# Projecting a memory's keys and values head by head between the expert pairs

## The edit

The third block's memory weights are laid out by head, eight heads of keys and values per kind (two layers of four), and stand at the end of the stream. Each of the 16 expert pairs now also projects one head, keys and values in turn: GpSimd's queue loads its 0.52 MB of weights, VectorE multiplies them by the norm's gains and later scales the product into a buffer, and GpSimd's queue stores it (0.13 MB) in `kept_d` in device memory. The eight half-units leave each third-block layer, which loads its keys and values back from `kept_d` instead. The memory source lies in `H` during the pairs. The expert homes change places: the first transfers go to other regions, the third home (`A`) serves as a slot for two late chunks of the second block, and the first homes' transfers are issued at other points. Cut to its core:

```diff
+def by_head(w):
+    return w.reshape(KT, P, 4, P).transpose(1, 2, 0, 3).reshape(1, P, CH)
...
-        out += [columns(g("mem_wkv")), w[::-1] if l == "l0" else w, columns(g("mem_wq")), rows(g("mem_wo"))]
+        out += [w[::-1] if l == "l0" else w, columns(g("mem_wq")), rows(g("mem_wo"))]
         out += [up_pairs(g("ffn2_wg"), g("ffn2_wu")), rows_22(g("ffn2_wd"))]
+    out += [by_head(half) for l in ("l0", "l1") for half in np.split(f(f"{l}_mem_wkv_3"), 2, 1)]
...
+        WEIGHT_PLACES = (0, 1, 4, 2, 3)
+        W = [WEIGHTS[:, s * CH:(s + 1) * CH] for s in WEIGHT_PLACES]
...
+        W.append(A[:, 0:CH])
+        A_SLOT = SLOTS
...
-        MEM = {"l0": A[:, 12 * T:20 * T], "l1": A[:, 16 * T:24 * T]}
+        MEMORY_WEIGHTS = small[:, SMALL["w_pool"][0]:SMALL["w_lr_up"][1]]
+        MEMORY_HEAD = [RSTD_X[:, :], V[:, 2516:2516 + T]]
...
-        HOMES = [A[:, :], WEIGHTS[:, 2 * CH:4 * CH], WEIGHTS[:, 0:2 * CH], WEIGHTS[:, 4 * CH:6 * CH]]
+        HOMES = [WEIGHTS[:, 2 * CH:4 * CH], WEIGHTS[:, 0:2 * CH], A[:, :], WEIGHTS[:, 4 * CH:6 * CH]]
...
-        late_order = [2, 3, 0, 1, 4]
-        loads_early = [sum(1 for c in range(MOE_FIRST) if c % PRE_SLOTS == s) if s < PRE_SLOTS else 0 for s in range(SLOTS)]
-        PAIR_FILLS = [4, 3, 3, 3]
+        late_order, late_freed = [3, 4, 0, 1, 2], [3, 3, 2, 2, 0]
+        early_slots = [c % PRE_SLOTS for c in range(MOE_FIRST - 4)] + [A_SLOT, 2, A_SLOT, 2]
+        loads_early = [early_slots.count(s) for s in range(SLOTS)]
+        MEMORY = (1, -1)
...
+        kept_d = nc.dram_tensor("memory_heads", (PAIRS, P, T), F32, kind="Internal").ap()
+        def memory_weights(i):
+            return stream[n_chunks + 2 * (i // 8) + i % 2][:, i % 8 // 2 * 1024:(i % 8 // 2 + 1) * 1024]
...
-            def layer_memory_half(l, n, bank=None):
-                u, second = n // 2, n % 2
-                key = (f"{l}_mem_k", u) if u < 2 else (f"{l}_mem_v", u - 2)
-                if not second:
-                    memory_used[0] = next_chunk() if u % 2 == 0 else memory_used[0]
-                    ring_bank(key) if bank is None else banks.begin(pe, key, bank)
-                w, (b, _) = memory_used[0], banks.of[key]
-                for j in range(KT):
-                    if u < 2:
-                        if n == 0:
-                            pe.wait_ge(sem("mem_scaled"), {"l0": 0, "l1": KT}[l] + j + 1)
-                        col = (2 * u + second) * P
-                        ins = mm(PS[b][:, second * T:(second + 1) * T], w[:, j * 512 + col:j * 512 + col + P], tile(MEM[l], j),
-                                 j == 0, j == KT - 1, True)
-                    elif j // 4 == second:
-                        ins = mm(PS[b][:, :], tile(MEM[l], j)[:, (u - 2) * P:(u - 1) * P], w[:, j * 512:(j + 1) * 512],
-                                 j == 0, j == KT - 1, True)
-                if second:
-                    ins.then_inc(banks.filled[b], 1)
-                    if u == 1:
-                        end_chunk()
-                    if u == 3:
-                        end_kept()
-                if n == 6:
-                    keep_back()
...
+                def memory_head():
+                    pe.wait_ge(sem("memory_scaled"), i + 1)
+                    ps = begin(MEMORY)
+                    of = lambda k: MEMORY_WEIGHTS[:, k * P:(k + 1) * P]
+                    for t in range(2 if p else 1):
+                        for k in range(KT):
+                            if p:
+                                ins = pe.matmul(ps[:, t * P:(t + 1) * P], tile(H, k)[:, t * P:(t + 1) * P], of(k),
+                                                start=k == 0, stop=k == KT - 1)
+                            else:
+                                ins = pe.matmul(ps[:, 0:T], of(k), tile(H, k), start=k == 0, stop=k == KT - 1)
+                    ins.then_inc(L.filled[MEMORY[0]], 1)
+                if L.memory and not first:
+                    memory_head()
...
                     release(spread(first))
+                    if first:
+                        pe.wait_ge(sem("memory_source_loaded"), 16)
+                        memory_head()
...
-                        for n in {0: (0, 1), 1: (2,), 5: ()}.get(i, (i + 2,)):
-                            layer_memory_half(l, n, bank=4 if n == 6 else None)
                         if 1 <= i <= 4:
                             hh = i - 1
                             b = banks.begin(pe, ("diff", "turned", hh), 6)
                             pe.wait_ge(sem("diff_probs"), hh + 1)
                             turn_probs(b, ex(2 * hh), True).then_inc(banks.filled[b], 1)
-                            if i == 1:
-                                layer_memory_half(l, 3)
...
-                        if p < 7:
-                            layer_memory_half(l, p, bank=7 if p < 2 else 4)
-                        elif p > 7:
+                        if p > 7:
...
+            def memory_scaled(i, two):
+                weights = MEMORY_WEIGHTS.rearrange("p (k n) -> p k n", k=KT)
+                gains = S("mem_gains")[:, bass.ds(two * 8, 8)]
+                dve.wait_ge(sem("memory_weights_loaded"), i * 16 + 16)
+                dve.tensor_tensor(weights, weights, gains.unsqueeze(2).broadcast_to([P, KT, P]), ALU.mult
+                                  ).then_inc(sem("memory_scaled"), 1)
+            def memory_head(i, two, p, first):
+                ps = PS[MEMORY[0]]
+                first_lots.wait_filled(dve, i, MEMORY)
+                if not first:
+                    dve.wait_ge(sem(("memory_keys_stored", "memory_values_stored")[p]), two * 16)
+                if p:
+                    by_token = lambda ap: ap.rearrange("p (t n) -> p t n", t=2)
+                    factors = RSTD_M[:, T:T + 2].unsqueeze(2).broadcast_to([P, 2, P])
+                    ins = dve.tensor_tensor(by_token(MEMORY_HEAD[p]), by_token(ps[:, 0:T]), factors, ALU.mult)
+                else:
+                    ins = dve.tensor_tensor(MEMORY_HEAD[p], ps[:, 0:T], FACTOR_M, ALU.mult)
+                ins.then_inc(first_lots.emptied[MEMORY[0]], 1)
...
+            banks.wait_emptied(sp, ("v2", "common", 0))
+            first_home(0)
+            for c in range(MOE_FIRST - 7, MOE_FIRST - 4):
+                early(c, c - PRE_SLOTS + 1)
+            sp.wait_ge(released, MOE_FIRST - 6)
+            first_home(2, 1, sem("home2_begun"))
+            banks.wait_filled(sp, ("sb", "out", 7))
+            load(before + MOE_FIRST - 4, A_SLOT, W[A_SLOT][:, :])
+            sp.wait_ge(released, MOE_FIRST - 5)
+            first_home(1)
+            for c in range(MOE_FIRST - 3, MOE_FIRST):
+                early(c, c - 1)
+            sp.wait_ge(released, MOE_FIRST - 1)
+            first_home(2, 0)
+            banks.wait_filled(sp, ("mem2_o", 3))
+            first_home(3)
+            for n in range(MOE_HOMES, 2 * MOE_CHUNKS):
...
+            banks.wait_filled(pool, ("w_pool", 1))
+            pool.dma_start(MEMORY_WEIGHTS, memory_weights(0)).then_inc(sem("memory_weights_loaded"), 16)
...
+            banks.wait_filled(pool, ("h_tok", 1, 1))
+            pool.dma_start(H[:, :], mem3_d).then_inc(sem("memory_source_loaded"), 16)
+            for i in range(PAIRS):
+                first_lots.wait_filled(pool, i, MEMORY)
+                if i + 1 < PAIRS:
+                    pool.dma_start(MEMORY_WEIGHTS, memory_weights(i + 1)).then_inc(sem("memory_weights_loaded"), 16)
+                first_lots.wait_emptied(pool, i, MEMORY)
+                pool.dma_start(kept_d[i], MEMORY_HEAD[i % 2]
+                               ).then_inc(sem(("memory_keys_stored", "memory_values_stored")[i % 2]), 16)
...
-                pool.dma_start(MEM[l], mem3_d).then_inc(sem("mem_loaded"), 16)
+                if l == "l0":
+                    for kind in ("keys", "values"):
+                        pool.wait_ge(sem(f"memory_{kind}_stored"), 16 * (PAIRS // 2))
+                banks.wait_filled(pool, {"l0": ("idx", 1, 3), "l1": ("l1_v", "common", 1)}[l])
+                heads = lambda at: bass.AP(tensor=kept_d.tensor, offset=(n - 1) * 8 * P * T + at, ap=[[T, P], [2 * P * T, 4], [1, P]])
+                keys_src = bass.AP(tensor=kept_d.tensor, offset=(n - 1) * 8 * P * T, ap=[[T, P], [2 * P * T, 4], [1, T]])
+                pool.dma_start(R[:, 0:4 * T].rearrange("p (h t) -> p h t", h=4), keys_src).then_inc(sem("memory_keys_loaded"), 16)
+                for t in range(2):
+                    pool.dma_start(V[:, 2048 + t * 512:2560 + t * 512].rearrange("p (h n) -> p h n", h=4), heads(P * T + t * P)
+                                   ).then_inc(sem("memory_values_loaded"), 16)
```

More of the change, by code:

```diff
@@ L67 @@
     GAINS += [(f"{_l}_{n}", f"{_l}_{n}_3", 8)
-              for n in ("ffn1_norm", "mix_norm", "mem_norm", "mem_src_norm", "ffn2_norm")]
+              for n in ("ffn1_norm", "mix_norm", "mem_norm", "ffn2_norm")]
     GAINS += [(f"{_l}_{n}", f"{_l}_{n}_3", 1) for n in ("mem_q_norm", "mem_k_norm")]
@@ L78 @@
```

(113 more changed lines are left out.)

13 lines of the change are left out of this document (removed).

## The computation

```python
def memory_xattn(h, m, wq, wkv, qg, kg, wo):
    bsz, seq, _ = h.shape
    q = rmsnorm_3((h @ wq).reshape(bsz, seq, M_HEADS, M_DIM), qg)
    k, v = jnp.split(m @ wkv, 2, axis=-1)
    k = rmsnorm_3(k.reshape(bsz, -1, M_HEADS, M_DIM), kg)
    v = v.reshape(bsz, -1, M_HEADS, M_DIM)
...
# in each layer of third_block:
        h = h + memory_xattn(rmsnorm_3(h, mg), rmsnorm_3(mem, sg), wq, wkv, qg, kg, wo)
```

## The kernel as it stood

| what | before |
|---|---|
| measured time, median of 3 runs | 2974.47 us (2973.97 to 2975.77) |
| span of the profiled execution (its page) | 2972.0 us |
| TensorE busy | 2865.7 us (96%) |
| VectorE busy | 1332.4 us (45%) |
| ScalarE busy | 574.6 us (19%) |
| moved by DMA | 719.01 MB, mean 242 GB/s |
| chain that ended last | PE 84%; DMA 11%; DVE 2%; ACT 2% |

### Profiler output for the unedited kernel

One profiled execution on the slowest core, in us unless ns is written; L12 is line 12 of the kernel. 1 busy time (PEld: TensorE's weight loads), 2 busy tenths in 40 slices (PEclk: granted clock), 3 DMA queues, 4 the chain that ended last, 5 costly groups with the idle time before them and its releaser, 6 DMA issues.

```text
span 2972.0 us, 44412 instructions
## 1 busy us (share of the span) xinstructions
PE 2865.7 (96%) x18646; PEld 2220.4 (75%) x18646; DVE 1332.4 (45%) x2543; ACT 574.6 (19%) x1235; POOL 9.9 (0%) x19
## 2 busy tenths in 40 slices
PE   9999999999999999899899999999999999999999
PEld 7988999868443343333334599987899999977999
DVE  6432896522211111211121566655566665643665
ACT  2220331231211111111111210144310110153110
POOL 0000000000000000000000000000000000000000
PEclk9999999999999999999999999999999999999999
DMA  6334544334999999999999944540444444531441
GB/s 247 131 114 149 191 171 170 142 113 163 380 432 430 431 433 433 431 431 432 431 431 432 368 167 171 209 167 29 170 171 171 170 171 171 213 114 73 183 171 72
DMA packets 41387, 719.01 MB, mean 242 GB/s; under 512 B 4396, under 2 KB 4652, under 8 KB 10368
## 3 DMA queue, kind: packets, MB, share of 16 engines
q1 hardware_dynamic: 38112, 703.51, 58.9%
q0 software_dynamic: 2384, 10.76, 1.0%
q10 hardware_dynamic: 720, 2.23, 0.2%
HBM read 715.36 MB, written 1.12 MB: 241 GB/s over the span
## 4 chain that ended last, share of the span: by engine, by line
PE 84%; DMA 11%; DVE 2%; ACT 2%; issue 1%; SPq 0%; POOL 0%; DVEq 0%; ACTq 0%
PE ps L635 64%; DMA sb_weights<-stream 11%; PE ps L1577 9%; PE ps L1603 5%; PE ps L1480 2%; PE ps L1536 2%; PE ps L972 1%; PE ps L1521 0%; ACT sb_weights L1797 0%; ACT sb_k L2197 0%; PE ps L923 0%; DVE sb_softmax_stats L2477 0%; ACT sb_squares L1878 0%; DVE sb_squares L2323 0%; PE ps L1563 0%
## 5 line engine op out<-in xcount | busy, mean ns | idle before, releaser
L635 PE MATMUL ps<-sb_h,sb_weights 128*128 128x128 f32 (+2 forms) x3376 | 531.4, 314 | 4.7 <-DVE sb_h L2356 2.9
L635 PEld LDWEIGHTS ps<-sb_h,sb_weights 128*128 128x128 f32 (+1 forms) x3376 | 479.7, 192 | 39.5 <-DVE sb_h L2356 3.6
L1577 PE MATMUL ps<-sb_weights,sb_k 128*64 128x512 f32 x1536 | 340.2, 595 | 12.5 <-ACT sb_k L2197 6.4
L3006 DVE TENSOR_TENSOR sb_v<-ps,sb_small 128x256 f32<-128x256 f32 x128 | 48.4, 419 | 638.8 <-PE ps L1521 638.8
L635 PE MATMUL ps<-sb_weights 128*128 128x256 f32 (+1 forms) x1744 | 301.9, 329 | 7.8 <-ACT sb_weights L1797 5.5
L635 PEld LDWEIGHTS ps<-sb_weights 128*128 128x128 f32 x1744 | 267.4, 191 | 34.3 <-issue 6.7
L1577 PEld LDWEIGHTS ps<-sb_weights,sb_k 128*64 128x64 f32 x1536 | 107.3, 137 | 214.3 <-issue 202.4
L635 PE MATMUL ps<-sb_v,sb_weights 128*128 128x128 f32 x2240 | 265.3, 275 | 0.0
L635 PEld LDWEIGHTS ps<-sb_v,sb_weights 128*128 128x128 f32 x2240 | 257.5, 192 | 0.0
L635 PE MATMUL ps<-sb_a,sb_weights 128*128 128x128 f32 (+1 forms) x1640 | 234.9, 300 | 1.1 <-DVE sb_a L2789 1.1
L635 PEld LDWEIGHTS ps<-sb_a,sb_weights 128*128 128x128 f32 x1640 | 216.5, 191 | 13.2 <-issue 3.5
(11 more groups left out here) (361 smaller groups left out, 3281.4 us busy)
## 6 DMA issues: line engine op xcount, KB each, us to landing
sb_weights<-stream SPq DMA_DIRECT2D x142, 2048.0 KB, 7.8
sb_weights<-stream SPq DMA_DIRECT2D x69, 4096.0 KB, 28.2
sb_a<-stream SPq DMA_DIRECT2D x24, 4096.0 KB, 27.4
sb_weights<-stream SPq DMA_DIRECT2D x12, 1024.0 KB, 20.5
sb_a<-mem POOLq DMA_DIRECT2D x3, 1024.0 KB, 15.3
sb_a<-tables POOLq DMA_DIRECT2D x1, 2048.0 KB, 14.0
sb_a<-tables POOLq DMA_DIRECT2D x1, 1536.0 KB, 12.5
sb_small<-small SPq DMA_DIRECT2D x1, 1173.5 KB, 17.6
```

Of the source, the lines that this page charges most:

```text
L635: ins = pe.matmul(out, lhsT, rhs, start=start, stop=stop, skip_group_check=skip)
L1577: ins = pe.matmul(ps[own[e], :], XG[:, k * PAIR + e * LOT:k * PAIR + (e + 1) * LOT], w[e](k * 512, 512), start=k == 0, stop=k == KT - 1)
L3006: ins = dve.tensor_tensor(by_lot(z, s), by_lot(PS[TURNED[c][0]][:, :], s), bias.unsqueeze(3).broadcast_to([P, 2, 2, LOT]), ALU.add)
```

## A guess before measuring

The prediction took the expert pairs to be bound by the DMA transfer of expert weights. 23 us more there less 14 us in the third block made 9 us slower: 2983 us, range 2968 to 2994.

## On the chip

The edit hardly moved the run time (+0.47%).

The changed kernel takes 2988.40 us (median of 4 runs, 2987.86 to 2989.17), the kernel before in the same comparison 2975.12 us (2973.97 to 2975.88): a ratio of 1.0047, 95% interval 1.0035 to 1.006, 13.3 us slower. The span of the profiled execution went from 2972.0 to 2986.7 us.

What follows compares the result with a forecast made beforehand.

Steps and rivals of the forecast that it cites:

- first term: Expert pairs: the added weight loads and stores on a saturated DMA lengthen the pairs by 23 us.
- its second, the 14 us: Third block: taking out 28.7 us of TensorE work in half-units returns 14 us.
- The added traffic: Expert pairs: 0.655 MB more at 432 GB/s costs 1.5 us a pair, some 24 us less about 1 us.
- A head's eight matmuls: Expert pairs: one more head takes TensorE about 1.8 us, inside 4.9 us of slack, so it costs nothing.
- The expert homes' new places: Expert pairs: homes load earlier, but the fourth and fifth transfers still wait as before, so given nothing.
- The third block: Half-units of about 1.8 us, eight per layer, leave; 14 us of 28.7 us of TensorE work returns.
- First layer: Third block's differential attention: VectorE is busy 9.4 us of 10, so only 3 us returns.
- Second layer: Third block's band attention: TensorE is busy all the time, so 8 us of 12.5 us returns.
- Memory attentions: Third block: removing the last half-units, in the memory attention, returns 2 to 3 us.

## Review

### Why the prediction was right, and where some of its steps were not

The main cause of the measured 13.3 us is traffic put into a stage that the DMA engines already filled. With only the loads and stores added to the kernel before, no projection and the homes unchanged, the time rose by 25.6 us (2999.83 against 2974.24 us), and the 16 expert pairs took 24.0 us more. The work taken out of the third block gave back 14.1 us. The profiled executions are 14.7 us apart: 24.0 us as with the traffic alone, 3.2 more in the pairs, 3.3 at the program's end, less 1.8 ahead of the pairs and 14.1 in the third block. The forecast was 9 us (23 in the pairs less 14); against the profiled 14.7 it lacks 2.4 us in and ahead of the pairs and the 3.3 us at the end, which has no known cause. Its first term was right for its reason; its second, the 14 us, came out by luck.

- **The added traffic, forecast at 23 us.** Right in mechanism and in size: going by bytes, 0.655 MB a pair at 432 GB/s, gave 1.5 us a pair, 24 us for 16, and the traffic alone cost 24.0. In the changed kernel the pairs grew by 27.2 us.
- **A head's eight matmuls put at about 1.8 us, inside TensorE's slack at no cost.** This step failed. I divided a row's busy time by its count, but each float32 matmul leaves two records in this trace (64 matmuls of the keys' heads, 128 records), and the row I took was not that of the half-units' keys, which reads 29.4 us for 128 records. A head costs 3.6 us, a half-unit in the third block as much. The pair with full homes rose from 53.3 to 55.9 us, so TensorE is now only 4 us a pair behind the transfers, and in the first pairs, where the homes are full, its length counts: with seven eighths of the heads' matmuls left out, the pairs were 3.9 us shorter, and from 750 to 800 us the DMA engines were busy 0.87 of the time, not 0.82. The Trainium skill, page "FP8 and Floating Point Precision", section "TensorE Precision Notes", gives true float32 four passes through the array; by it, if a pass takes a cycle a column, eight matmuls of 256 columns at 2.4 GHz are an estimated 3.4 us, and the trace agrees with 3.5 to 3.6.
- **The expert homes' new places, given nothing.** The net is near nothing, but two sizes hide in it. The pairs begin 1.8 us earlier, and while they run the DMA engines move 402.1 MB, 3.2 less than with the traffic alone (405.4), an estimated 7.5 us. But homes that are full sooner must wait for TensorE's releases before they are loaded again: from 750 to 800 us the DMA engines were busy 0.82 of the time (0.99 before, 1.00 with the traffic alone), some 9 us unused. No run changed the homes alone, so this account is read from the traces and not shown by a run.
- **The third block, forecast at 14 us back.** The sum was met, 14.1 us, by errors that cancel: that is luck. The work to be had was 58 us, not 28.7, from the same misread row (which gives 29.5 for sixteen half-units), and its parts came out otherwise.
- **First layer, forecast 3 us back.** None came, 0.4 us was lost. That VectorE bounds the stretch with the differential attention was right: the chain of waits there is VectorE from 2019 to 2053 us, and with half of its search rounds left out the stretch shortened by 3.6 us. VectorE's work did end 2 us sooner, counted from the pairs' last spread, but then the way from there to the output projection took 2.5 us longer, with a granted clock of 0.55 in the window 2050 to 2060 us: the first TensorE pieces take 0.87 and 1.29 us where they took 0.52 and 0.67 at 1.00. That the clock costs these 2.5 us is argued from the records; the run with matmuls put back did not settle it for this place.
- **Second layer, forecast 8 of 12.5 us.** It gave 17.3 of about 25 us, a similar share of a sum twice as large. The chain of waits after the change shows what stops it: a pair of heads takes 4.25 us, of which ScalarE's exponentials and copies hold 2.5. These are pieces of that chain (start us, duration us, what), one period:

```profile
2672.71 0.87 PE ps L658 x8
2673.58 0.49 PE ps L957 x3
...
2674.87 1.00 ACT sb_weights L1879 x5
2675.88 1.04 ACT sb_weights L1796 x3
2676.92 0.04 issue
2676.96 0.87 PE ps L658 x8
```

- **Memory attentions, forecast 2 to 3 us back.** Wrong in sign: they lost 2.8 us. The last half-unit stood where TensorE otherwise waits for the softmax. Without it TensorE idles, the granted clock falls (0.76 from 2740 to 2750 us), and the next 16 records take 5.78 us instead of 3.72. With 3.6 us of useless matmuls put there the second layer's stretch fell from 57.8 to 55.2 us, and the clock was 1.00. The Trainium skill, page "TensorE: Matmul & The Clock Gate", section "What's actually happening", describes the lower clock as the default and activity as what releases it; the windows here agree, 0.50 in the first layer and 0.76 in the second after idle stretches, and 1.00 in the second with the useless matmuls.

### What to carry to other kernels

Before work moves into another engine's slack, list all that moves with it: here TensorE had 4.9 us a pair to spare, but the weights came along, and the DMA engines had none: 24.0 us. Work that stood where TensorE waited for others was nearly free here and kept its clock up, so taking it away returned only what the next limit allowed (14 of 58 us). Loading a buffer sooner helps only until it is full: here the DMA engines then stood for some 9 us until TensorE released the first one. Count records per instruction in a trace before dividing a group's time by its count.

### What was not expected of the hardware

Adding useless TensorE work shortened a stretch: 55.2 instead of 57.8 us in the second layer's memory attention, through the granted clock. And the program's end grew: from the end of TensorE's last piece to the end of the span it took 5.7 us before and 9.0 us after, and 8.3 us with nothing but 32 transfers of GpSimd's queue added to the kernel before. The last stores are issued and land as before, and the profile names nothing for these 3 us, so their cause stays open.
